# Gate weights of branch v in four parts, and the bias table behind the first value pass

**Profile.** One profiled execution on the slowest core, in us unless ns is written; L12 is line 12 of the kernel. 1 busy time (PEld: TensorE's weight loads), 2 busy tenths in 40 slices (PEclk: granted clock), 3 DMA queues, 4 the chain that ended last, 5 costly groups with the idle time before them and its releaser, 6 DMA issues.

```text
span 1735.7 us, 26557 instructions; the slowest of 8 cores (1716.3 to 1735.7 us)
## 1 busy us (share of the span) xinstructions
PE 1626.5 (94%) x10774; PEld 1002.9 (58%) x10774; DVE 497.0 (29%) x821; ACT 270.4 (16%) x466; POOL 95.1 (5%) x135
## 2 busy tenths in 40 slices
PE   6789999999999976999999999999999999999992
PEld 2579887455555543444444444444444488888882
DVE  0044110155555643993001001100100111111148
ACT  0211101144444421332000000000000000000000
POOL 2100000000000010000001010000000001000000
PEclk9899999999999998999999999999999999999996
DMA  9998979224433399445449467444444254555424
GB/s 142 152 169 139 153 93 124 66 54 86 86 77 67 62 187 199 131 143 130 73 73 140 77 101 127 77 73 73 73 75 83 37 170 68 84 86 92 74 98 146
DMA packets 154975, 180.57 MB, mean 104 GB/s; under 512 B 54591, under 2 KB 105279, under 8 KB 154344
## 3 DMA queue, kind: packets, MB, share of 16 engines
q0 software_dynamic: 63152, 114.30, 42.3%
q1 hardware_dynamic: 88620, 59.85, 12.7%
q10 hardware_dynamic: 3084, 4.72, 2.1%
HBM read 270.03 MB, written 27.82 MB: 172 GB/s over the span
## 4 chain that ended last, share of the span: by engine, by line
PE 81%; DMA 8%; DVE 7%; issue 2%; POOL 1%; SPq 1%; ACT 0%; DVEq 0%; ACTq 0%; POOLq 0%
PE psf L326 64%; PE psf L401 13%; DMA woc<-wout 3%; DMA ring<-winsg 3%; DMA trilf<-tril 2%; DVE Y L1071 1%; DVE Y L1075 1%; DVE xr L1014 1%; DVE xr L1030 1%; DMA xc<-xo 1%; PE psf L459 1%; PE psf L460 1%; DVE xr L1034 0%; PE psf L512 0%; PE psf L513 0%
## 5 line engine op out<-in xcount | busy, mean ns | idle before, releaser
L326 PE MATMUL psf<-x1T,gu 128*128 128x512 bf16 x2816 | 609.8, 380 | 0.0
L326 PEld LDWEIGHTS psf<-x1T,gu 128*128 128x128 bf16 x2816 | 275.9, 98 | 333.1 <-issue 2.2
L1057 DVE TENSOR_TENSOR hTa<-psf,sgt 128x512 bf16<-128x512 f32 x64 | 44.2, 691 | 393.7 <-PE psf L326 390.7
L783 ACT ACTIVATE sgt<-psf 128x512 f32<-128x512 f32 x88 | 52.5, 597 | 543.5 <-PE psf L326 543.5
L401 PE MATMUL psf<-xTh,ring 128*128 128x512 bf16 x512 | 126.9, 379 | 0.0
L401 PE MATMUL psf<-xTo,ring 128*128 128x512 bf16 x512 | 124.9, 379 | 0.0
L326 PE MATMUL psf<-wdA,hTa 128*128 128x256 bf16 x1024 | 117.0, 273 | 0.0
L326 PE MATMUL psf<-wdB,hTa 128*128 128x256 bf16 x1024 | 117.0, 273 | 0.0
L326 PE MATMUL psf<-ring,xTh 128*128 128x256 bf16 x1024 | 112.9, 273 | 4.1 <-issue 4.1
L326 PEld LDWEIGHTS psf<-ring,xTh 128*128 128x128 bf16 x1024 | 100.0, 98 | 16.6 <-issue 4.8
L326 PEld LDWEIGHTS psf<-wdA,hTa 128*128 128x128 bf16 x1024 | 100.2, 98 | 11.8
(11 more groups left out here) (150 smaller groups left out, 1365.7 us busy)
## 6 DMA issues: line engine op xcount, KB each, us to landing
gu<-wgu POOLq DMA_DIRECT2D x44, 1024.0 KB, 8.5
wdA<-wd POOLq DMA_DIRECT2D x16, 704.0 KB, 15.1
wdB<-wd POOLq DMA_DIRECT2D x16, 704.0 KB, 15.5
xTh<-xTh POOLq DMA_DIRECT2D x8, 1024.0 KB, 41.1
ring<-winqk POOLq DMA_DIRECT2D x8, 1024.0 KB, 11.2
woc<-wout POOLq DMA_DIRECT2D x8, 1024.0 KB, 20.8
Y<-x1d SPq DMA_DIRECT2D x8, 1024.0 KB, 12.3
vd<-vst SPq DMA_DIRECT2D x96, 64.0 KB, 10.4
```

The source lines that it names most:

```text
L326: ins = e.matmul(ps[:, 0:width], lhsT=lhs(k), rhs=rhs(k), start=(k == 0), stop=(k == n - 1))
L783: e.activation(out=sgt[tb][:, :], in_=bank(name)[:, :], func=AF.Silu).then_inc(free[PS[name][0]], 1)
L1057: e.tensor_tensor(out=hT_ap(f, slice(tb * 512, (tb + 1) * 512)), in0=bank(name)[:, :], in1=sgt[tb][:, :], op=ALU.mult).then_inc(free[PS[na ...
```

**Timings so far.**

| what | before |
|---|---|
| time, median of 3 runs | 1736.9 us (1735.86 to 1741.02) |
| profiled execution, its own time | 1737.29 us |
| span of its slowest core (core 4) | 1735.7 us |
| spans of the eight cores | 1716.3 to 1735.7 us |
| TensorE matmul busy, core 4 | 1626.5 us (94%) |
| VectorE busy, core 4 | 497.0 us (29%) |
| core 4, 60 to 90 us: TensorE busy, granted clock | 24.16 of 30.00 us, 0.83 |
| core 4, 100 to 160 us: TensorE busy, granted clock | 60.00 of 60.00 us, 1.00 |

**Reference program.**

```python
hcat = x @ w_in[l]                                   # (2, 4096, 4608)
q_d, k_d, v_d, u_sg, v_sg, q_m = jnp.split(hcat, cuts, axis=-1)
o_dil = dilated_mixture_attn(heads(q_d), heads(k_d), heads(v_d), rel_bias)   # T5 bias on the logits
o_sg = spatial_gating(jax.nn.gelu(u_sg), jax.nn.gelu(v_sg), sg_ln_g[l], sg_ln_b[l],
                      w_spatial[l], b_spatial[l])    # u * (tril(W) LayerNorm(v) + b) in chunks of 128
o_mem = memory_cross_attn(q_m, mem, w_mem_kv[l])
mix = jnp.concatenate([o_dil, o_sg, o_mem], axis=-1) @ w_out[l]
x = layer_norm(DEEPNORM_ALPHA * x + mix, ln1_g[l], ln1_b[l])
f = (jax.nn.silu(x @ w_gate[l]) * (x @ w_up[l])) @ w_down[l]
x = layer_norm(DEEPNORM_ALPHA * x + f, ln2_g[l], ln2_b[l])
```

**Change tried.** The ninth chunk of the u phase is split in two. The first gate weights (`ring[2]`, 1 MB in bfloat16) load as four parts with semaphores of their own, and TensorE keeps all eight groups of the first gate pass open and adds four of the 16 slices of the contraction to each as a part lands. The bias table's matmuls and their copies move from between the gate passes to behind the first of the four value passes. The SyncE queue of constants starts when the fourth part has landed, with the layer norm's `sgg` and `sgb` first; `wsTf`, `trilf` and `bsbc` come last and have their own semaphore, and the multiply that makes `wsTm` moves to the start of the third value pass.

```diff
-KS = [range(0, 1), range(1, 2)] + [range(2 * i, 2 * i + 2) for i in range(1, 8)]
+KS = [range(0, 1), range(1, 2)] + [range(2 * i, 2 * i + 2) for i in range(1, 7)] + [range(14, 15), range(15, 16)]
+KG = [range(4 * i, 4 * i + 4) for i in range(4)]
...
-                for s in range(9):
+                for s in range(10):
                     e.wait_ge(p0_in[s], 32)
-                    if s < 8:
+                    if s < 9:
...
-                for pi in range(2):
-                    e.wait_ge(ring_in[2 + pi], 16)
+                for s in range(4):
+                    e.wait_ge(vg_in[s], 16)
                     for t in range(8):
-                        group(("vg", pi, t), lambda k: xTo[:, k, t * 128:(t + 1) * 128], lambda k: ring[2 + pi][:, k, :], 256)
-                    if pi == 0:
-                        e.wait_ge(consts, 3)
-                        for r in range(3):
-                            ps = begin(("rel", r))
-                            e.matmul(ps[:, 0:384], lhsT=relrep[:, :, :].rearrange("p a h -> p (a h)"), rhs=ohs[:, r, :],
-                                     start=True, stop=True).then_inc(full[PS["rel", r][0]], 1)
+                        ps = begin(("vg", 0, t)) if s == 0 else bank(("vg", 0, t))
+                        for k in KG[s]:
+                            ins = e.matmul(ps[:, 0:256], lhsT=xTo[:, k, t * 128:(t + 1) * 128], rhs=ring[2][:, k, :],
+                                           start=(k == 0), stop=(k == 15))
+                        if s == 3:
+                            ins.then_inc(full[PS["vg", 0, t][0]], 1)
+                e.wait_ge(ring_in[3], 16)
+                for t in range(8):
+                    group(("vg", 1, t), lambda k: xTo[:, k, t * 128:(t + 1) * 128], lambda k: ring[3][:, k, :], 256)
...
                 for p in range(4):
-                    e.wait_ge(ring_in[p], 16 if p < 2 else 32)
+                    e.wait_ge(ring_in[p], 32 if p == 3 else 16)
+                    if p == 1:
+                        e.wait_ge(consts, 3)
+                        for r in range(3):
+                            ps = begin(("rel", r))
+                            e.matmul(ps[:, 0:384], lhsT=relrep[:, :, :].rearrange("p a h -> p (a h)"), rhs=ohs[:, r, :],
+                                     start=True, stop=True).then_inc(full[PS["rel", r][0]], 1)
...
-                e.wait_ge(c1_in, 80)
-                e.tensor_tensor(out=wsTm[:, :, :], in0=wsTf[:, :, :], in1=trilf[:, :].unsqueeze(1).broadcast_to([128, 4, 128]),
-                                op=ALU.mult).then_inc(consts, 1)
-                for r in range(3):
-                    name = ("rel", r)
-                    wait_full(e, name)
-                    e.tensor_copy(out=gsb[:, r, :], in_=bank(name)[:, 0:384]).then_inc(free[PS[name][0]], 1)
...
                 for p in range(4):
+                    if p == 1:
+                        for r in range(3):
+                            name = ("rel", r)
+                            wait_full(e, name)
+                            e.tensor_copy(out=gsb[:, r, :], in_=bank(name)[:, 0:384]).then_inc(free[PS[name][0]], 1)
+                    if p == 2:
+                        e.wait_ge(c2_in, 48)
+                        e.tensor_tensor(out=wsTm[:, :, :], in0=wsTf[:, :, :],
+                                        in1=trilf[:, :].unsqueeze(1).broadcast_to([128, 4, 128]),
+                                        op=ALU.mult).then_inc(consts, 1)
...
+                            if c == 0:
+                                e.wait_ge(c1_in, 32)
...
-                for s in range(9):
+                for s in range(10):
...
-                cast(ring[2][:, :, :], piece(d_winsg, 0)).then_inc(ring_in[2], 16)
+                for s in range(4):
+                    ks = slice(KG[s][0], KG[s][-1] + 1)
+                    cast(ring[2][:, ks, :], piece(d_winsg, 0)[:, ks, :]).then_inc(vg_in[s], 16)
...
-                e.wait_ge(ring_in[3], 16)
+                e.wait_ge(vg_in[3], 16)
+                e.dma_start(out=sgg[:, :], in_=bcast_rows(d_sgg, 512)).then_inc(c1_in, 16)
+                e.dma_start(out=sgb[:, :], in_=bcast_rows(d_sgb, 512)).then_inc(c1_in, 16)
                 e.dma_start(out=relx[0:32, :], in_=d_rel.ap()).then_inc(c0_in, 16)
...
-                e.dma_start(out=sgg[:, :], in_=bcast_rows(d_sgg, 512)).then_inc(c1_in, 16)
-                e.dma_start(out=sgb[:, :], in_=bcast_rows(d_sgb, 512)).then_inc(c1_in, 16)
-                e.dma_start(out=bsbc[:, :, :], in_=bcast_rows(d_bsp, 512).rearrange("p (g i) -> p g i", i=128)).then_inc(c1_in, 16)
-                e.dma_start(out=wsTf[:, :, :], in_=d_wsT.ap().rearrange("p (g i) -> p g i", i=128)).then_inc(c1_in, 16)
-                e.dma_start(out=trilf[:, :], in_=d_tril.ap()).then_inc(c1_in, 16)
+                e.dma_start(out=wsTf[:, :, :], in_=d_wsT.ap().rearrange("p (g i) -> p g i", i=128)).then_inc(c2_in, 16)
+                e.dma_start(out=trilf[:, :], in_=d_tril.ap()).then_inc(c2_in, 16)
+                e.dma_start(out=bsbc[:, :, :], in_=bcast_rows(d_bsp, 512).rearrange("p (g i) -> p g i", i=128)).then_inc(c2_in, 16)
```

More of the change, by code:

```diff
@@ L249, in build_program @@
         free = [sem(f"free{b}") for b in range(8)]
-        p0_in = [sem(f"p0_in{s}") for s in range(9)]
+        p0_in = [sem(f"p0_in{s}") for s in range(10)]
         ring_in = [sem(f"ring_in{i}") for i in range(4)]
         xth_in = [sem(f"xth_in{i}") for i in range(4)]
-        c0_in, c1_in, ln1g_in, ln1b_in, ln2_in = sem("c0_in"), sem("c1_in"), sem("ln1g_in"), sem("ln1b_in"), sem("ln2_in")
+        c0_in, c1_in, c2_in, ln1g_in, ln1b_in, ln2_in = sem("c0_in"), sem("c1_in"), sem("c2_in"), sem("ln1g_in"), sem("ln1b_in"), sem("ln2_in")
+        vg_in = [sem(f"vg_in{s}") for s in range(4)]
         mem_in, kvs_in = sem("mem_in"), [sem("kvs_in0"), sem("kvs_in1")]
@@ L389, in _ @@
                 halo_values(3)
-                qm_groups((2, 3), 2, 3)
+                qm_groups((2, 3), 2, 2)
                 def qk_feed(h):
```

**Predicted.** TensorE was taken to alternate between waits for loads and short work. Gains of 19.4 us less 1.5 and 1 us were put at net 17 us, so 1720 us, range 1713 to 1729.

**After the run.** Run time stayed within half a per cent, down by 0.39%.

| what | before | changed |
|---|---|---|
| time, median of 21 runs each | 1739.05 us | 1730.98 us |
| ratio to the kernel before | | 0.9961 (95% interval 0.9949 to 0.9973) |
| profiled execution, its own time | 1737.29 us | 1729.53 us |
| span of its slowest core | 1735.7 us (core 4) | 1727.9 us (core 5) |
| spans of the eight cores | 1716.3 to 1735.7 us | 1714.3 to 1727.9 us |

The account below looks back on a forecast made before the run.

Parts of the forecast that it names:

- the waits for the table's operands and for the table's bank: Around the bias table, slowest core: TensorE's 5.83 us wait for operands and 4.58 us wait for the bank's copy-out go.
- that for the first gate weights: Ahead of the first gate pass, slowest core: TensorE's 2.94 us wait for all of these weights is removed.
- the slow matmuls behind them: Matmuls after the waits, 143 and 163 ns apart, would run at 110 ns, shrinking these stretches by 2.7 and 1.5 us.
- The sum: Removed idle time 13.4 us, faster matmuls 2.7 and 1.5, and the halved last input chunk 1.8: together 19.4 us.
- its deductions: Taken back: 1.5 us because part 0 follows the eight evictions of u, 1 us for a late value or memory weight.
- the one of 14.13 us: At the bias table: its operands get one more pass of 14.13 us in which to arrive.
- the table's copy no longer stands behind the load of the mask `trilf`: The copy out of the table's bank leaves its place behind the multiply wanting trilf, whose load took 27.64 us.
- 1 us for weights that arrive late: Value and memory passes: deducted 1 us for a late weight, since passes come earlier against an unchanged stream of loads.
- the forecast of 17 us: Whole kernel: net gain after the deductions, giving 1720 us; faster by over 0.3% was given 0.91.
- Another core's unbroken window from 103 to 160 us: A core without a gap there was taken to show an earlier start is kept, though such cores gain less.
- The rival named: Loads set value and memory passes, finer descriptors cost a few us, all gain returns: 1738 us; within 0.3% given 0.06.

**Why the prediction was wrong.**

Right: the waits for the table's operands and for the table's bank vanished, that for the first gate weights went from 2.94 to 0.76 us, and the slow matmuls behind them went with them. On the slowest core TensorE was through two gate passes, the table and two value passes at 110.2 us, where before it was at 130.1 (the first mix at 133.56 less two value groups of 1.75): 19.9 us. The sum gave 19.4 before its deductions and 16.9 behind them; that 19.4 comes so close is in part luck, since the table's own matmuls took 2.20 us where they had taken 4.17, which the sum leaves out. The table's operands got two more passes and not the one of 14.13 us that the prediction names, which changed nothing, as their wait is gone. That the parts and the move need each other wasn't said, but the runs bear it out: with the four parts alone the kernel measured 0.9990 of the kernel before, since TensorE then waited 7.7 to 10.0 us for the table's operands; with the table's move alone 0.9979, with an interval that holds 1.

The main cause of the outcome is that TensorE lost what it had won in waits that the prediction put at nothing or at 1 us. In the changed kernel it is one wait, for the masked spatial weights: with what follows from it, it took 9.3 of the 19.9 us won. Two steps of the prediction failed, and with the first one repaired the second held the time where it was.

Left out: the multiply. The prediction says that the table's copy no longer stands behind the load of the mask `trilf`. True of the copy, but it left out where the other half of that pair went. The multiply that makes the masked spatial weights moved to the start of VectorE's third value pass, and TensorE's wait for it has always stood ahead of its own third value pass. Before, the multiply was done at 94.9 us and that wait never showed. Now it stands behind eight layer-norm chains, VectorE comes to it at 116.7, and TensorE, ready at 110.2, waits 7.45 us. In the changed kernel 7.45 us of waiting plus 1.9 us of matmuls at a lower granted clock (169 against 110 ns) give back 9.3 of the 19.9 us, so that the first spatial mix, the first reader of these weights, comes 10.7 us earlier. The trace shows it on every core (6.8 to 7.6 us), and making the multiply early took the wait away on every core. That there would be a wait could be worked out beforehand: in the kernel before VectorE's first value copy came 2.0 us after the first value pass began, the eight chains were through 32.2 us later, and the table's copies and the multiply took 1.5 and 0.7, together 36.4 us; TensorE's two value passes took 28.0 and the table 4.2. That gives an estimate of some 4 us, less than the 7.45 measured.

Too small: 1 us for weights that arrive late. In the changed kernel the long wait for the masked weights hid this term. With that wait taken away, TensorE waited 1.5 to 6.8 us for the memory weights on seven of eight cores, and up to 2.4 us for the fourth value weights. Side by side on another chip the first mix then came 8.5 us earlier on the mean of the cores than in the changed kernel, but the third halo pass (the value passes over the tokens read ahead) only 2.0 us, and the kernel measured 0.9931 against 0.9935, no difference that can be told from noise. So the forecast of 17 us wouldn't have come true without the oversight either: with the wait removed the kernel measured 0.9937 and 0.9931 of the kernel before on two chips, 11 and 12 us; the changed kernel's 0.9935 on the second of them is 11 us, its 0.9961 in the result 7 us, with intervals that overlap. That the loads are what holds it then is read from the traces; no run brought the loads earlier. Another core's unbroken window from 103 to 160 us was no proof that an earlier start is kept: that core had its first mix at 124.9 us. With the masked weights early, all fifteen cores that had it at 112.6 us or before waited for the memory weights, and the one that had it at 113.4 did not.

The other 2.9 us of the changed kernel (10.7 us at the first mix, 7.8 at the end of the span) went between the mix and the end: 1605.0 us on the slowest core after, 1602.1 on the slowest before. The slowest of eight cores isn't the same core: in the changed kernel this stretch ran from 1592.6 to 1605.0 us by core, and the time is that of the core that draws the long one. Of these 12.4 us, 5.0 lie between the start of the third halo pass and the attention, where the slow core stands 3.43 us, and 6.8 in the output projection (161.1 against 154.3 us), where TensorE waits for the output weights. The prediction has no term for this spread.

The rival named, that the stream of loads takes all the gain back, was half right: in these runs it took what lay beyond some 11 us. Its other half, that the finer loads are themselves slower, is not shown: with the parts alone the kernel measured 0.9990.

**What to carry to other kernels.**

When work moves, list every instruction that moves with it and every wait on its result, and compare the two engines' clocks from a common start: a producer behind 35 us of its own engine's queue is late for a consumer that needs it after 30, however idle that engine looks on average. A wait placed ahead of a whole pass, and not ahead of its first reader, adds to it: moving only that wait cut it from 7 us to 3 to 4. And before counting a gain as kept, ask which transfer the earlier consumer meets next, and whether the queue can bring it earlier at all.

**What the runs showed of the hardware.**

Loads asked for earlier didn't land earlier while the queues were full: with the masked weights made early, against the changed kernel on the same chip, the memory weights were issued 7.5 us earlier on the mean of the eight cores (140.3 instead of 147.8 us), and the second of their loads landed 0.7 us later (174.3 instead of 173.6). On the slowest of these cores, from 100 to 180 us, the GpSimd queue took 89.6% of the 16 DMA engines and the SyncE queue, with the stores of the values, 18.2% (a share counts the time that packets took, so that the sum can pass 100%). The Trainium skill says on its page "Trainium Kernel Development and Optimization", section Key Constraints, that DMAs from SyncE, ScalarE and GpSimd run on the same 16 engines and interleave; the shares of this trace, which together fill the engines, agree.

The cores part in three places. With the masked weights early the slowest and the fastest core end 21.1 us apart, and had their first mix 0.4 us apart: 6.1 us come from there to the third halo pass (the waits for loads), 5.1 from its start to the attention, and 9.9 in the output projection, where TensorE waited for the output weights 7.8 us on the fastest core and 16.5 on the slowest:

```profile
  DMA woc<-wout: 7.8, 1
  DMA woc<-wout: 16.5, 1
```

In the third halo pass four cores had a gap of 2.1 to 3.4 us between 226 and 243 us, for which the profile names no releaser; they ended at 1714.1 to 1724.2 us, and the four without it at 1703.1 to 1709.7. The gap comes between matmuls of one pass whose weights had long been in. The traces point at TensorE's own instructions: on three of the four, and on every core of the changed kernel that stands over 1 us in that pass, the gap is behind the same matmul, the 108th, and a packet of the queue that the profile calls instruction landed 0.8 to 2.9 us before the engine went on (on the slowest core of the changed kernel landed at 233.0, on at 234.4). On the cores without a gap that packet had landed before TensorE came to this place. Why it comes late on some cores wasn't tried and stays open.
